# Hybrid decoder block on eight cores: three more raw places in the middle, split weights kept in rings of three and six

### What does this kernel compute?

```python
h = rmsnorm(x, g_attn)
proj = h @ w_in                       # 2048 x 6144: q, k, v of three groups of heads
out_a = dilated_attention(qa, ka, va, table_a)              # 6 heads
out_b = diff_attention(qb, kb, vb, table_b, lam, ...)       # 4 heads, two maps
out_c = stick_breaking_attention(qc, kc, vc)                # 6 heads
x = x + concatenate([out_a, out_b, out_c]) @ w_out          # 2048 x 2048
h = rmsnorm(x, g_mlp)
x = x + square(relu(h @ w_mlp_in)) @ w_mlp_out              # 2048 x 8192, 8192 x 2048
return rmsnorm(x, g_final)
```

### What was edited?

Three extra places more, nine in all. Extra 6 is `work[:, 0:2048]` (the dead scores, ahead of them the query rows) and extra 7 the space of `own_stationary`, each filled once and not used again (`USED_ONCE`); extra 8 is the fourth place of `w_parts`, a raw place from unit 32 on for good. For this `w_parts` and `own` become one tensor, with a second float32 tensor over the same bytes. The values are split in a ring of three, one half later than before (half n+1 at weigh step n, only 0 to 2 in steps 22, 24, 26), so `wo` starts at n=31. The late ring has six places. In MLP segment 3 the splits leave out h=0 to 2 instead of 0 to 3, after which each half is split at the same point as before. The first units of the other extra places move by one or two.

```diff
-RAW_RING, EXTRA = 9, 6
-SPLIT_RING, LATE_RING = 4, 7
+RAW_RING, EXTRA = 9, 9
+SPLIT_RING, WV_RING, LATE_RING = 4, 3, 6
...
-WV_SPLIT_AT = (22, 24, 26, 28)
+WV_SPLIT_AT = (22, 24, 26)
...
-        if 2 <= n < WEIGHS - 2:
-            use("wv", n + 2)
+        if 2 <= n < WEIGHS - 1:
+            use("wv", n + 1)
...
-        w_parts = sb("w_parts", [P, SPLIT_RING, 2, 1024], F32R)
+        with nc.sbuf_tensor("w_parts_and_own", [P, SPLIT_RING + 1, 2, 1024], F32R) as w_parts:
+            own = w_parts[:, SPLIT_RING, :, :].rearrange("p t c -> p (t c)")\
+                .rearrange("p (k t q) -> p k t q", k=NK, t=2)
+        raw_places = sb("raw_in_place_of_parts_or_own", [P, SPLIT_RING + 1, 2048])
...
-        extra += [same_place[:, 0:2048], same_place[:, 2304:4352]]
+        extra += [same_place[:, 0:2048], same_place[:, 2304:4352],
+                  work[:, 0:2048], raw_places[:, SPLIT_RING, :], raw_places[:, SPLIT_RING - 1, :]]
+        USED_ONCE = (RAW_RING + 6, RAW_RING + 7)
...
-        EXTRA_FIRST = {3: UNIT["wk", 4] + 10, 1: UNIT["wk", 4] + 22, 0: UNIT["wk", 4] + 31, 2: UNIT["wk", 4] + 45,
-                       4: UNIT["wk", 4] + 40, 5: UNIT["wk", 4] + 49}
+        AFTER = {3: 11, 1: 21, 0: 29, 2: 46, 4: 41, 5: 51, 6: 24, 7: 31, 8: 8}
+        EXTRA_FIRST = {e: UNIT["wk", 4] + later for e, later in AFTER.items()}
...
-            held.append(u)
+            if SLOT[u] not in USED_ONCE:
+                held.append(u)
...
-            late = w - W_NUM["wo", 0, 0]
-            if late < SPLIT_RING:
+            wv, late = w - W_NUM["wv", 0, 0], w - W_NUM["wo", 0, 0]
+            if wv < 0:
                 return w_parts[:, w % SPLIT_RING, :, :], W_ORDER[w - SPLIT_RING] if w >= SPLIT_RING else None
-
-            place = (w_parts[:, 0, :, :], w_parts[:, 1, :, :], w_parts[:, 2, :, :], w_parts[:, 3, :, :],
+            if late < 0:
+                return w_parts[:, wv % WV_RING, :, :], W_ORDER[w - (WV_RING if wv >= WV_RING else SPLIT_RING)]
+
+            place = (w_parts[:, 2, :, :], w_parts[:, 0, :, :], w_parts[:, 1, :, :],
                      x_parts[:, 0, :, :], x_parts[:, 1, :, :], probs_parts)[late % LATE_RING]
+            if late < WV_RING:
+                return place, W_ORDER[w - WV_RING]
...
+                if u == EXTRA_FIRST[6]:
+                    sp.wait_ge(s_tr, TILES)
+                if u == EXTRA_FIRST[7]:
+                    sp.wait_ge(s_backa, 3)
+                if u == EXTRA_FIRST[8]:
+                    sp.wait_ge(*MULTIPLIED["wqac", 11, 1])
...
-                    if (n > 0 or h >= 4) and not (n == LEAD_GIVEN_UP and h < 4) and done[0] < len(ORDER):
+                    if (n > 0 or h >= 4) and not (n == LEAD_GIVEN_UP and h < 3) and done[0] < len(ORDER):
```

More of the change, by code:

```diff
@@ L188, in build @@
         raw = sb("raw", [P, RAW_RING, 2048])
-        w_parts = sb("w_parts", [P, SPLIT_RING, 2, 1024], F32R)
+        with nc.sbuf_tensor("w_parts_and_own", [P, SPLIT_RING + 1, 2, 1024], F32R) as w_parts:
+            own = w_parts[:, SPLIT_RING, :, :].rearrange("p t c -> p (t c)")\
+                .rearrange("p (k t q) -> p k t q", k=NK, t=2)
+        raw_places = sb("raw_in_place_of_parts_or_own", [P, SPLIT_RING + 1, 2048])
         x_parts = sb("x_parts", [P, 2, 2, 1024], F32R)
-        own = sb("own_stationary", [P, NK, 2, NQ], F32R)
         rows_hi = own[:, :, :, :].rearrange("p k t q -> p (k t q)").rearrange("p (t c) -> p t c", t=4)
```

### Where does the old version spend its time?

One profiled execution on the slowest core, in us unless ns is written; L12 is line 12 of the kernel. 1 busy time (PEld: TensorE's weight loads), 2 busy tenths in 40 slices (PEclk: granted clock), 3 DMA queues, 4 the chain that ended last, 5 costly groups with the idle time before them and its releaser, 6 DMA issues.

```text
span 740.3 us, 8984 instructions; the slowest of 8 cores (729.7 to 740.3 us)
## 1 busy us (share of the span) xinstructions
PE 641.4 (87%) x3300; PEld 508.4 (69%) x3300; DVE 583.7 (79%) x643; ACT 519.0 (70%) x671; POOL 4.9 (1%) x13
## 2 busy tenths in 40 slices
PE   4799999999989999997579999998787777777775
PEld 1588899999989889865468877765454444444442
DVE  3599945757669889899697899987788777777775
ACT  4587735646686877786578889877667766766664
POOL 0000010000000000000000000000000000000000
PEclk9899999999999999998877888888899999999998
DMA  8999999877885899999999999999999999999991
GB/s 257 340 336 338 332 277 327 260 239 236 275 281 173 239 336 316 289 330 339 345 343 342 322 346 341 343 337 335 339 340 345 338 337 339 343 339 338 337 296 41
DMA packets 32826, 227.69 MB, mean 308 GB/s; under 512 B 3744, under 2 KB 3872, under 8 KB 5712
## 3 DMA queue, kind: packets, MB, share of 16 engines
q1 hardware_dynamic: 31792, 225.10, 91.3%
q10 hardware_dynamic: 992, 2.03, 1.3%
HBM read 226.53 MB, written 0.58 MB: 307 GB/s over the span
## 4 chain that ended last, share of the span: by engine, by line
PE 39%; DMA 34%; DVE 19%; ACT 4%; issue 2%; SPq 0%; ACTq 0%; DVEq 0%
PE bank L1220 39%; DVE w_parts L893 9%; DMA work<-w_down 9%; DMA queries_and_late_slots<-w_down 9%; DMA raw<-w_up 9%; DMA raw<-w_down 5%; DVE x_parts L893 5%; DMA raw<-wqb 2%; DVE softplus_and_probs L893 2%; ACT w_parts L579 2%; ACT x_parts L579 1%; DVE work L1164 0%; PE bank L1326 0%; DVE carried_ring L1084 0%; DVE hidden L1174 0%
## 5 line engine op out<-in xcount | busy, mean ns | idle before, releaser
L893 DVE TENSOR_TENSOR w_parts<-raw,w_parts 128x1024 fp32r<-128x1024 f32 x139 | 166.3, 1221 | 27.1 <-ACT w_parts L579 26.9
L579 ACT ACTIVATE w_parts<-raw 128x1024 fp32r<-128x1024 f32 x139 | 141.5, 1050 | 38.7 <-PE bank L1220 12.6
L1220 PE MATMUL bank<-w_parts,own_stationary 128*128 128x512 f32 x496 | 146.0, 435 | 23.7 <-DVE w_parts L893 23.5
L1220 PEld LDWEIGHTS bank<-w_parts,own_stationary 128*128 128x128 f32 x496 | 94.7, 205 | 66.5 <-DVE w_parts L893 43.8
L893 DVE TENSOR_TENSOR x_parts<-raw,x_parts 128x1024 fp32r<-128x1024 f32 x86 | 104.0, 1221 | 24.9 <-ACT x_parts L579 24.6
L579 ACT ACTIVATE x_parts<-raw 128x1024 fp32r<-128x1024 f32 x86 | 89.2, 1052 | 16.7 <-DMA raw<-w_down 9.3
L1220 PE MATMUL bank<-w_parts,hidden 128*128 128x512 f32 x292 | 87.0, 438 | 12.3 <-DVE w_parts L893 12.2
L893 DVE TENSOR_TENSOR w_parts<-work,w_parts 128x1024 fp32r<-128x1024 f32 x68 | 80.2, 1220 | 12.7 <-ACT w_parts L579 12.5
L1220 PEld LDWEIGHTS bank<-w_parts,hidden 128*128 128x128 f32 x292 | 55.8, 207 | 38.1 <-DVE w_parts L893 29.5
L1220 PE MATMUL bank<-carried_ring,x_parts 128*128 128x384 f32 (+4 forms) x480 | 80.4, 314 | 0.9 <-DVE carried_ring L899 0.7
L579 ACT ACTIVATE w_parts<-work 128x1024 fp32r<-128x1024 f32 x68 | 68.5, 1052 | 15.4 <-DMA work<-w_up 7.1
(11 more groups left out here) (176 smaller groups left out, 773.2 us busy)
## 6 DMA issues: line engine op xcount, KB each, us to landing
raw<-w_up SPq DMA_DIRECT2D x37, 1024.0 KB, 33.2
raw<-w_down SPq DMA_DIRECT2D x35, 1024.0 KB, 32.0
work<-w_down SPq DMA_DIRECT2D x19, 1024.0 KB, 33.0
work<-w_up SPq DMA_DIRECT2D x18, 1024.0 KB, 31.4
raw<-wv SPq DMA_DIRECT2D x13, 1024.0 KB, 10.3
raw<-wqac SPq DMA_DIRECT2D x12, 1024.0 KB, 19.0
raw<-wk SPq DMA_DIRECT2D x10, 1024.0 KB, 17.9
queries_and_late_slots<-w_up SPq DMA_DIRECT2D x9, 1024.0 KB, 24.1
```

The source lines that it names most:

```text
L579: nc.scalar.activation(parts[:, 0, :], raw_half(half), ACT.Copy).then_inc(s_hi, 1)
L893: nc.vector.tensor_tensor(parts[:, 1, :], src, parts[:, 0, :].bitcast(F32), ALU.subtract)\
L1220: return nc.tensor.matmul(o, a, b, start=start, stop=True, skip_group_check=True)
```

### How long did it take before?

| | |
|---|---|
| median of 3 runs | 743.31 us (742.88 to 744.85) |
| the profiled execution | 742.0 us, span of its slowest core (4) 740.3 us |
| spans of its eight cores | 729.7 to 740.3 us |
| busy in the span of core 4 | PE 641.4, DVE 583.7, ACT 519.0 us |
| DMA | 227.69 MB, mean 308 GB/s |

### Did it help?

Change in run time: -0.64%.

The changed kernel takes **739.6 us** (median of 8 runs, 735.4 to 744.1) against 743.4 us before (741.3 to 746.0): a ratio of 0.9936, interval 0.9911 to 0.9961, so 0.4 to 0.9% faster. The forecast was 740.2 us, a ratio of 0.9958. The medians alone lie 3.8 us apart, the ratio stands for 4.8 us.

A forecast was written before the change was run, and what follows sets the result against it. The end was taken as the load queue's last dry moment, 303.07 us, plus bytes not yet issued. One unit more issued by then, 3.1 us, other terms 0: 743.3 - 3.1 = 740.2 us, range 739.0 to 741.5.

The forecast's parts named there:

- What bounds the kernel: Whole kernel: the end is 303.07 us plus all bytes not yet issued then, at some 337 GB/s, plus a tail.
- the moment: End of weigh step 31, 303.07 us: last time the load queue was almost dry, when SyncE's last wait for x ends.
- What a unit is worth: Loads at the end: one unit of 1024 KB takes 3.1 us at 336 to 338 GB/s.
- Part 1: Weigh steps up to 303 us: their end comes neither earlier nor later, also with the values ring of three; 0 us.
- Part 2: Loads issued by 303 us: one unit more, `wo` 12 behind the last x wait, only extra 8 counting; 3.1 us less.
- Part 3: SyncE's queue: new waits for the extra places cost between 0 and 0.6 us, swallowed by the next x wait; 0.
- the valley: Slices 8 to 16, GB/s falling to 173: the new places fill it between 110 and 240 us, as hidden work.
- Part 4: Later splits and late ring of six, from 306 us on: cost 0, between 0 and 2.5 us should the cover fail.
- the cover: Queue depth near 370 us: 10.5 us at its shallowest against 7.1 for a lone load, so 3.4 us absorb late places.
- won and not seen: Rival: queue dry near 370 us or another core last, 1 to 2.5 of 3.1 us lost; 742.3 us, chance 23%.
- All three places count: Rival: each new place fills 3.1 us of the mid-kernel gap; two give 737.1, three 734.0 us; chance 8%.
- Slower by the ring of six: Rival: in MLP segments 3 to 7 one place less stops the splits, eight stops giving 746.6 us; chance 6%.

The follow-up runs named there:

- the rings alone: The change without any of its three new places, keeping the rings of three and six and the moved splits, against the kernel before: 1.0004.
- the fourth split place alone: The change without extras 6 and 7, so only the fourth split place becomes a raw place, with rings of three and six: 0.9975 to the kernel before.
- the places used once alone: The change with extras 6 and 7 kept, extra 8 left out, rings of four and seven and splits placed as before: 0.9989 to the kernel before.
- the change beside the last experiments: The changed kernel once more, on the chip of two kernels with another order of the places: 0.9954 to the kernel before.
- the third split place: The change with a values ring of two, late ring of five and a further split place as raw place (seventeen alive): 0.9968 to the kernel before.
- the same with the order altered: The kernel with seventeen places, places of the x units taken one place later in the order of loads: 0.9941, second run 0.9947, to the kernel before.
- the change with that order: The change with sixteen places alive, only the places of the x units taken one place later in the order of loads: 0.9945 to the kernel before.

### Why was the prediction right, and where it was not?

**What bounds the kernel** was right, and is shown: 3.6 us of TensorE ahead of the moment cost 3.1 us, 7 to 8 us behind 520 us cost nothing that can be measured. One reading under it was wrong: the 7.1 us to the landing of the load of 303.07 us are not those of a lone load. The last load ahead of it, of 292.91 us, landed 13.6 us after its issue, at 306.5 us, so the load behind it stood 3.4 us in the queue. A load that the change issued at 278.41 us into an empty queue landed after 4.9 us. First the two loads of 292.43 and 292.91 us before, then this one:

```profile
DMA to landing us min/median/max: 10.9/12.3/13.6
...
DMA to landing us min/median/max: 4.9/4.9/4.9
```

The engines were idle around 303 us only in part (DMA share 0.91 and 0.92 in the 11 us ahead and behind).

**What a unit is worth** was right: 3.1 us forecast, 3.0 measured by taking one away.

**Part 1 (the moment itself).** The ring of three was expected to cost nothing, and the rings alone measure 1.0004. TensorE's largest wait in the weigh steps is the same 2.0 us after as in the earlier trace rows:

```profile
PE bank L1235 <- issue: 2.0, 2, 1.3
```

The sign I had named for it, that every stage ends within 1 us of before, failed in the first profile (4.8 us on core 3), and with it the sign that the last wait ends near 303 us. I had left the granted clock of TensorE out of the working: it shifts the moment between executions by more than the change is worth.

**Part 2 (how many units).** The count was right, `wo` 12 behind the last wait, and three measurements of the change (0.9936, 0.9956, 0.9954; their mean is 0.9949 or 3.8 us) all have the 0.9958 of one unit in their intervals. The first is half as large again as forecast by its ratio, 4.8 against 3.1 us, and 3.8 us by its medians; how much of that is the change and how much the fast loads of those executions is not settled.

That the places used once are worth 0 is by the times only bounded, to less than about 2.7 us: 0.9989 alone, and 0.0019 between the change and the fourth split place alone, both point to a gain of about 1 us that no interval confirms. The traces say more. These are the stretches from the start to about 10 us past the moment, with the mean GB/s at the end: before, one raw place less, the places used once alone, the fourth split place alone, the change beside the last experiments, the third split place (core 6), the same with the order altered (second run), and the change with that order:

```profile
0.00:313.07 313.07, 289.83 (x1991) 268.27 (x1991) 229.48 (x299) 210.89 (x315) 4.86 (x13) 0.99 0.89 285
0.00:312.29 312.29, 290.43 (x1991) 268.60 (x1991) 229.43 (x299) 210.98 (x315) 4.86 (x13) 0.99 0.87 283
0.00:312.30 312.30, 289.60 (x1991) 268.18 (x1991) 229.44 (x299) 211.01 (x315) 4.86 (x13) 0.99 0.87 286
0.00:312.69 312.69, 289.77 (x1974) 267.88 (x1975) 228.21 (x298) 210.05 (x314) 4.86 (x13) 0.98 0.88 289
0.00:310.44 310.44, 288.55 (x1981) 266.32 (x1981) 228.18 (x298) 210.03 (x314) 4.85 (x13) 0.99 0.89 292
0.00:311.03 311.03, 285.87 (x1965) 264.59 (x1966) 225.71 (x296) 207.53 (x311) 4.85 (x13) 0.99 0.91 292
0.00:313.12 313.12, 288.17 (x1964) 267.13 (x1965) 225.70 (x295) 207.31 (x311) 4.86 (x13) 0.98 0.89 292
0.00:310.00 310.00, 287.09 (x1973) 265.50 (x1974) 228.37 (x298) 210.37 (x314) 4.87 (x13) 0.99 0.91 296
```

Time by rate, that is 89.2, 88.4, 89.3, 90.4, 90.6, 90.8, 91.4 and 91.8 MB, each to about 0.2 MB by the rounding of the rate, and a unit is 1.05 MB. The bytes moved follow the number of the load behind the last wait (`wo` 11, 10, 11, 12, 12, 12, 13 and 13) and not the number of places. The places used once bring no unit, alone or in the change.

One of my own signs did show: *the forecast falls if the last dry moment of the queue is no longer at 303 us*. With the whole change it isn't: the engines are idle one wait earlier (share 0.34 over 281 to 292 us after) and full from there on, while with the fourth split place alone they are idle in part around 303 us as before (0.86 over 292 to 303 us). The sum held because each has moved the same bytes by then. But a further unit helps the change only if it is issued ahead of the earlier idle stretch, which the prediction did not say.

**Part 3 and the valley.** Here a step failed. I had written that the valley is filled between 110 and 240 us. It is not: three of its slices are emptier than before. The places let loads be issued sooner and SyncE then stands longer in front of the next place of x, so an average over the valley says nothing. The new waits of SyncE cost nothing that shows, as expected (0.9989 with the places used once alone).

**Part 4 (the ring of six, the cover).** Right: no cost with the rings alone. The cover I had put at 3.4 us less 1 to 2. It was mis-sized: against the 4.9 us of the load into an empty queue, 10.5 us are 5.6 us of cover. Nor was it the ring that took from it: with the rings alone the load of 369.4 us lands after 10.9 us. The unit that is won accounts for it: the loads run 3.1 us earlier and the places come back when they did, which would leave 10.5 - 3.1 = 7.4 us. The shallowest loads of three profiles of the change land after 7.9, 7.4 and 9.8 us. The next unit shows the end of the cover: the rival *won and not seen*, with the queue dry near 370 us, does not hold for the change, but it takes 1.3 and 2.4 of the 3.1 us from the kernels with one more unit.

**The rivals.** *All three places count* fails, by the two places alone (0.9989), by the seventeenth (0.9968) and by the bytes above. The rule that it was drawn from, in the Trainium skill (Perfetto Trace Analysis, Optimization Strategy; the prediction names the section ahead of it), speaks of gaps that can mean too little SBUF. The runs agree that places are short, as one raw place less costs 3.0 us; it doesn't follow that every gap is worth its length. *Slower by the ring of six* fails by 1.0004.

### What carries over to other kernels?

When a kernel is bound by its loads at the end, look for the last moment at which its load queue was dry, and count what has been issued by then (the bytes moved shortly behind it, from the trace, tell it better than a difference of a few microseconds between times); buffers, reordering and faster arithmetic count only as far as they change that moment or that number. A buffer that is used once ahead of that moment, or a queue that waits in order for the wrong buffer behind it, is worth little. Each gain makes the next shallow point of the queue shallower, so read its depth (issue to landing, against that of a load issued into an empty queue) before adding another buffer, and look again where the last dry moment is.

### What was not expected of the hardware?

TensorE's mean granted clock over 36 to 207 us was 0.95 in one execution (core 3) and 1.00 in another, with the engine 99% busy both times, and the end of the weigh steps was 4.8 us later on that core. The rate of the late loads differs between executions of one kernel as well: a mean of 341.8 GB/s over slices 18 to 35 in the first profile of the change, 338 and 335 GB/s from 375 us on in the one beside the last experiments. One per cent of that rate is 4 us of the end, more than what was measured here; only many runs side by side tell 3 us apart.
